# Up to 32 rows of each expert in a small tile of its own, and experts ordered by their number of full tiles

**Profiler page.** One profiled execution on the slowest core, in us unless ns is written; L12 is line 12 of the kernel. 1 busy time (PEld: TensorE's weight loads), 2 busy tenths in 40 slices (PEclk: granted clock), 3 DMA queues, 4 the chain that ended last, 5 costly groups with the idle time before them and its releaser, 6 DMA issues. The chain is left out here.

```text
span 1313.2 us, 21253 instructions
## 1 busy us (share of the span) xinstructions
PE 1199.1 (91%) x6981; PEld 904.3 (69%) x6982; DVE 699.1 (53%) x1195; ACT 579.8 (44%) x861; POOL 206.7 (16%) x164
## 2 busy tenths in 40 slices
PE   5999899999799989969993699999999999999985
PEld 3799777877355658537872577777778877777751
DVE  2457534343466657646546784678531454475237
ACT  3665533110355554323333365678531454475226
POOL 0000000000000000003331213233320022113156
PEclk8899899999899999969996699999999999999987
DMA  9997921249869968975325695999551455687574
GB/s 331 367 329 263 343 98 66 74 154 336 312 210 370 311 220 296 283 225 173 121 101 187 240 342 197 388 387 387 210 222 61 128 212 220 240 322 275 223 266 165
DMA packets 102029, 316.95 MB, mean 241 GB/s; under 512 B 12845, under 2 KB 21533, under 8 KB 95290
## 3 DMA queue, kind: packets, MB, share of 16 engines
q1 hardware_dynamic: 85354, 274.25, 60.0%
q0 software_dynamic: 6432, 23.33, 4.9%
q10 hardware_dynamic: 10176, 18.49, 3.7%
HBM read 281.22 MB, written 101.93 MB: 292 GB/s over the span
## 5 line engine op out<-in xcount | busy, mean ns | idle before, releaser
L2637 POOL TENSOR_TENSOR e_downl<-e_wd,e_downh 128x1024 fp32r<-128x1024 f32 x30 | 77.5, 2602 | 145.4 <-ACT e_downh L2547 145.4
L2547 ACT CAST e_downh<-e_wd 128x1024 fp32r<-128x1024 f32 x64 | 62.3, 1046 | 74.1 <-DMA e_wd<-in_w_exp_down 74.1
L2740 PE MATMUL e_psY<-e_downh,e_hTh 128*128 128x512 f32 x208 | 88.0, 423 | 4.3 <-POOL e_downl L2637 2.4
L2740 PE MATMUL e_psG<-e_gateh,e_xTh 128*128 128x512 f32 x216 | 88.3, 409 | 3.6 <-DVE e_gatel L2661 2.4
L579 PE MATMUL n_psA<-n_wh,u_h 128*128 128x512 f32 (+1 forms) x216 | 88.2, 408 | 0.4 <-DVE n_wl L843 0.4
L2740 PE MATMUL e_psG<-e_uph,e_xTh 128*128 128x512 f32 x216 | 87.7, 406 | 0.0
L2741 PE MATMUL e_psG<-e_gateh,e_xTl 128*128 128x512 f32 x216 | 87.0, 403 | 0.0
L2742 PE MATMUL e_psG<-e_gatel,e_xTh 128*128 128x512 f32 x216 | 86.6, 401 | 0.0
L581 PE MATMUL n_psA<-n_wh,u_l 128*128 128x512 f32 (+1 forms) x216 | 85.7, 397 | 0.0
L580 PE MATMUL n_psA<-n_wl,u_h 128*128 128x512 f32 (+1 forms) x216 | 85.4, 395 | 0.0
L2741 PE MATMUL e_psG<-e_uph,e_xTl 128*128 128x512 f32 x216 | 85.3, 395 | 0.0
(11 more groups left out here) (426 smaller groups left out, 2602.8 us busy)
## 6 DMA issues: line engine op xcount, KB each, us to landing
e_wg<-in_w_exp_gate SPq DMA_DIRECT2D x16, 2048.0 KB
e_wu<-in_w_exp_up SPq DMA_DIRECT2D x16, 2048.0 KB
e_wd<-in_w_exp_down SPq DMA_DIRECT2D x16, 2048.0 KB, 13.4
out_k_s<-in_cache_win_k SPq DMA_DIRECT2D x8, 4088.0 KB, 23.9
out_v_s<-in_cache_win_v SPq DMA_DIRECT2D x8, 4088.0 KB, 34.1
a_wring<-in_w_ada SPq DMA_DIRECT2D x16, 1024.0 KB, 5.1
scratch_y<-e_y ACTq DMA_DIRECT2D x54, 256.0 KB, 5.0
n_wr<-in_w_in SPq DMA_DIRECT2D x20, 512.0 KB, 11.1
```

What stands on the lines that cost most here:

```text
L2547: nc.scalar.copy(w["down"][H_][:, k, :], ew["down"][:, k, :]).then_inc(s_dh.sem, s_dh.unit)
L2637: nc.gpsimd.tensor_tensor(w["down"][L_][:, k, :], ew["down"][:, k, :], w["down"][H_][:, k, :], ALU.subtract).then_inc(s_dp.sem, s_dp.unit)
L2740: nc.tensor.matmul(dst, left[H_], right[H_], start=first, stop=False)
```

**Starting point.**

- median of 3 runs: 1313.5 us (1311.85 to 1316.88)
- span of the profiled execution: 1313.2 us
- TensorE (PE) busy: 1199.1 us, 91%
- TensorE weight loads (PEld) busy: 904.3 us, 69%
- VectorE (DVE) busy: 699.1 us, 53%
- ScalarE (ACT) busy: 579.8 us, 44%
- GpSimd (POOL) busy: 206.7 us, 16%
- HBM read, written: 281.22 MB, 101.93 MB

**Task.**

```python
D_MODEL = 1024; D_EXPERT = 512; N_GROUPS = 4; N_EXP_PER_GROUP = 4; TOP_K_INNER = 2

g_prob = jax.nn.softmax(g_logits, -1)
_, g_idx = lax.top_k(g_logits, 1)
p_group = jnp.take_along_axis(g_prob, g_idx, -1)
e_logits = jnp.take_along_axis(e_logits, g_idx[..., None], axis=2)[:, :, 0]
top_v, top_i = lax.top_k(e_logits, TOP_K_INNER)
w_top = jax.nn.softmax(top_v, -1) * p_group
expert_id = g_idx * N_EXP_PER_GROUP + top_i
comb = jnp.sum(jax.nn.one_hot(expert_id, N_EXPERTS, dtype=F32) * w_top[..., None], axis=-2)
...
for g in range(N_GROUPS):
    hg = jnp.einsum('btd,edf->btef', u, wg[g])
    hu = jnp.einsum('btd,edf->btef', u, wu[g])
    act = jax.nn.silu(hg) * hu * comb[:, :, g, :, None]
    out = out + jnp.einsum('btef,efd->btd', act, wd[g], preferred_element_type=F32)
```

**Change tried.** Every expert first fills tiles of 128 rows and puts up to 32 rows that remain into a small tile of its own; where more than 32 remain, one more full tile takes them and the small tile is empty (its rows are computed all the same). An expert with 32 rows or fewer has no full tile; the first expert always has one. The experts are taken in ascending order of their number of full tiles. The work goes in rounds: each round has one full tile and one small tile, and each round loads a whole set of weights, also where no expert is left for its small tile (expert 0 then stands in). There are as many rounds as full tiles, 16 at least. The small tile multiplies in plain float32 from the raw weights: four matmuls beside each other, each on 32 columns of the array (a "column group") and with its own quarter of the output features. The raw weights must stay until this is done. The buffers that held two tiles hold one now, the loop goes over single rounds, and the special form of the last down projection is gone. Routing has a longer chain on VectorE to sort the experts and to choose the round of each small tile.

```diff
 FE = 512
 KF = FE // P
-SLOT_TILES = 2 * TOK // P + NE + 2
+SMALL = 32
+FULL = (2 * TOK - NE * (SMALL + 1)) // P + NE
+VISITS = FULL + 3
+COLS = FULL + NE
 ALPHA = 2.0 ** 0.25
 EPS = 1e-5
 NEG = -1e30
...
+        st.link(nc.vector.tensor_tensor(cmp[:, :, :], over(count[:, :], NT), under(steps_, NE), ALU.is_gt))
+        st.link(nc.vector.tensor_reduce(full[:, :], cmp[:, :, :], X, ALU.add))
+        st.link(nc.vector.tensor_scalar(full[:, 0:1], full[:, 0:1], 1.0, None, ALU.max))
+        st.after(nc.vector.tensor_scalar(slots_full[:, :], full[:, :], float(P), None, ALU.mult))
+        st.link(nc.vector.tensor_tensor(key[:, :], full[:, :], at["rank"], ALU.mult))
+        st.link(nc.vector.tensor_tensor(key[:, :], key[:, :], numbers, ALU.add))
+        st.link(nc.vector.tensor_tensor(lower_key[:, :, :], under(key[:, :], NE), over(key[:, :], NE), ALU.is_lt))
+        st.after(nc.vector.tensor_tensor(beyond[:, :, :], slotE[:, :, :], over(slots_full[:, :], NTT), ALU.is_ge))
+        st.link(nc.vector.tensor_tensor(lower_key[:, :, :], lower_key[:, :, :], under(full[:, :], NE), ALU.mult))
+        st.link(nc.vector.tensor_reduce(start[:, :], lower_key[:, :, :], X, ALU.add))
+        st.link(nc.vector.scalar_tensor_tensor(out=jump[:, :], in0=start[:, :], scalar=-float(P), in1=at["small"], op0=ALU.mult, op1=ALU.add))
+        st.after(nc.vector.tensor_tensor(jump[:, :], jump[:, :], slots_full[:, :], ALU.subtract))
+        st.link(nc.vector.scalar_tensor_tensor(out=slotE[:, :, :], in0=over(start[:, :], NTT), scalar=float(P), in1=slotE[:, :, :], op0=ALU.mult, op1=ALU.add))
+        st.link(nc.vector.tensor_tensor(beyond[:, :, :], beyond[:, :, :], over(jump[:, :], NTT), ALU.mult))
+        st.link(nc.vector.tensor_tensor(slotE[:, :, :], slotE[:, :, :], beyond[:, :, :], ALU.add))
         st.link(nc.vector.tensor_tensor(pick[:, :, :, :], hot[:, :, :, :],
                                         slotE[:, :, :].rearrange("p e t -> p t e").unsqueeze(1).to_broadcast([P, 2, NTT, NE]), ALU.mult))
         st.link(nc.vector.tensor_reduce(slot[:, :, :], pick[:, :, :, :], X, ALU.add))
         st.link(nc.vector.tensor_scalar(rounded[:, :, :], slot[:, :, :], -(P - 1) / 2, ROUND, ALU.add, ALU.add))
         st.link(nc.vector.tensor_scalar(tile_at[:, :, :], rounded[:, :, :], ROUND, None, ALU.subtract))
...
+    def visiting(v):
+
         st = Steps(v, s_tl)
-        st.after(nc.vector.tensor_copy(route["slot"][:, :, :], slot[:, :, :]))
-        st.link(nc.vector.tensor_tensor(ek[:, :, :], end[:, :].unsqueeze(1).to_broadcast([P, SLOT_TILES, NE]),
-                                        tiles_k.unsqueeze(2).to_broadcast([P, SLOT_TILES, NE]), ALU.is_le))
-        st.link(nc.vector.tensor_reduce(ekr[:, :], ek[:, :, :], X, ALU.add))
-        st.link(nc.vector.tensor_scalar(ekr[:, :], ekr[:, :], float(NE - 1), None, ALU.min))
-        st.after(nc.vector.tensor_copy(route["expert"][:, :], ekr[0:1, :]))
-        st.after(nc.vector.tensor_copy(route["end"][:, :], end[0:1, :]))
-        st.link(nc.vector.tensor_scalar(odd[:, :, :], table[0:1, at_tiles:at_tiles + SLOT_TILES].rearrange("p (i j) -> p i j", j=2)[:, :-1, 1:2],
-                                        end[0:1, NE - 1:NE], None, ALU.is_lt))
-        st.link(nc.vector.tensor_reduce(npair[:, :], odd[:, :, 0], X, ALU.add))
-        st.link(nc.vector.tensor_copy(route["pairs"][:, :], npair[:, :]))
+        over = lambda x, n: x.unsqueeze(2).to_broadcast([P, x.shape[1], n])
+        under = lambda x, n: x.unsqueeze(1).to_broadcast([P, n, x.shape[1]])
+        st.link(nc.vector.tensor_scalar(rounded[:, :, :], tile_at[:, :, :], -float(P * FULL), 0.0, ALU.add, ALU.max))
+        st.link(nc.vector.scalar_tensor_tensor(out=rounded[:, :, :], in0=rounded[:, :, :], scalar=SMALL / P - 1.0, in1=slot[:, :, :],
+                                               op0=ALU.mult, op1=ALU.add))
+        st.after(nc.vector.tensor_copy(route["slot"][:, :, :], rounded[:, :, :]))
+        st.link(nc.vector.tensor_scalar(no_full[:, :], full[:, :], 0.0, None, ALU.is_equal))
+        st.link(nc.vector.scalar_tensor_tensor(out=placed[:, :], in0=no_full[:, :], scalar=FAR, in1=start[:, :], op0=ALU.mult, op1=ALU.add))
+        st.link(nc.vector.tensor_tensor(begun[:, :, :], under(placed[:, :], VISITS), over(visits, NE), ALU.is_le))
+        st.link(nc.vector.tensor_reduce(nbegun[:, :], begun[:, :, :], X, ALU.add))
+        st.after(nc.vector.tensor_tensor(free[:, :], visits, nbegun[:, :], ALU.subtract))
+        st.link(nc.vector.tensor_scalar(turn_f[:, :], nbegun[:, :], -1.0, None, ALU.add))
+        st.after(nc.vector.tensor_copy(route["turn"][:, :], turn_f[0:1, :]))
+        st.link(nc.vector.tensor_tensor_scan(free_rank[:, :], one16[:, :], no_full[:, :], -1.0, ALU.mult, ALU.add))
+        st.link(nc.vector.tensor_tensor(ahead[:, :, :], under(free[:, :], NE), over(free_rank[:, :], VISITS), ALU.is_lt))
+        st.link(nc.vector.tensor_reduce(gap[:, :], ahead[:, :, :], X, ALU.add))
+        st.link(nc.vector.scalar_tensor_tensor(out=gap[:, :], in0=no_full[:, :], scalar=-FAR, in1=gap[:, :], op0=ALU.mult, op1=ALU.add))
+        st.link(nc.vector.scalar_tensor_tensor(out=placed[:, :], in0=gap[:, :], scalar=FAR, in1=placed[:, :], op0=ALU.add, op1=ALU.min))
+        st.link(nc.vector.tensor_tensor(at_visit[:, :, :], under(placed[:, :], VISITS), over(visits, NE), ALU.is_equal))
+        st.link(nc.vector.tensor_tensor(at_visit[:, :, :], at_visit[:, :, :], under(numbers, VISITS), ALU.mult))
+        st.link(nc.vector.tensor_reduce(visit_f[:, :], at_visit[:, :, :], X, ALU.add))
+        st.after(nc.vector.tensor_copy(route["visit"][:, :], visit_f[0:1, :]))
+        st.link(nc.vector.tensor_reduce(total[:, :], full[:, :], X, ALU.add))
+        st.link(nc.vector.tensor_scalar(total[:, :], total[:, :], float(NE), -1.0, ALU.max, ALU.add))
+        st.link(nc.vector.tensor_copy(route["last"][:, :], total[0:1, :]))
         v.sem_inc(s_ready.sem, s_ready.unit)
...
+        def each_round(eng, fn):
+
+            with eng.Fori(1, NE - 1) as t:
+                fn(t)
+            n = eng.value_load(route["last"][0:1, 0:1], min_val=NE - 1, max_val=FULL - 1)
+            with eng.Fori(NE - 1, FULL - 1) as t:
+                with eng.If(t < n):
+                    fn(t)
+            return n
+
+        def turn_of(eng, t):
+            return eng.value_load(route["turn"][0:1, ds(t, 1)], min_val=0, max_val=NE - 1)
+
+        def expert_at(eng, v):
+            return eng.value_load(route["visit"][0:1, ds(v, 1)], min_val=0, max_val=NE - 1)
 
...
+            def load_gate_up(e, v):
+                for j, name in enumerate(("gate", "up")):
+                    sp.wait_ge(s_sg.sem, s_sg.at(v))
+                    sp.wait_ge(s_used[j].sem, s_used[j].at(v))
+                    sp.dma_start(ew["gu"][:, j, :, :], a[f"w_exp_{name}"][ds(e, 1), :, :].rearrange("o (k p) f -> p (o k) f", p=P)).then_inc(s_gu_w[j].sem, s_gu_w[j].unit)
+
+            def load_down(e, v):
+                sp.wait_ge(s_sd.sem, s_sd.at(v))
+                for s in s_used_d:
+                    sp.wait_ge(s.sem, s.at(v))
                 sp.dma_start(ew["down"][:, :, :], a["w_exp_down"][ds(e, 1), :, :].rearrange("o (k p) f -> p (o k) f", p=P)).then_inc(s_d_w.sem, s_d_w.unit)
 
+            def visit(v):
+                e = expert_at(sp, v)
+                load_gate_up(e, v)
+                load_down(e, v)
 
...
-            load_down(NE - 1)
+            with sp.Fori(2, NE) as v:
+                visit(v)
+            n = sp.value_load(route["last"][0:1, 0:1], min_val=NE - 1, max_val=FULL - 1)
+            with sp.Fori(NE, FULL) as v:
+                with sp.If(v <= n):
+                    visit(v)
             for t in range(NT + 1):
...
+            def small_gate_up(v):
+                for s in s_gu_w:
+                    pe.wait_ge(s.sem, s.at(v + 1))
+                pe.wait_ge(s_se.sem, s_se.at(v + 1))
+                need(pe, s_sh, v)
+                need(pe, s_sy, v)
+                for k in range(KD):
+                    for j in range(QUAD):
+                        last = nc.tensor.matmul(small_gu[SMALL * j:SMALL * (j + 1), :], xsT[:, k, :], ew["gu"][:, :, k, j * P:(j + 1) * P],
+                                                start=(k == 0), stop=(k == KD - 1))
+                last.then_inc(s_sg.sem, s_sg.unit)
 
...
+            def small_down(v):
+                pe.wait_ge(s_she.sem, s_she.at(v + 1))
+                pe.wait_ge(s_d_w.sem, s_d_w.at(v + 1))
+                need(pe, s_sy, v)
+                for k in range(KF):
+                    for j in range(QUAD):
+                        last = nc.tensor.matmul(small_y[SMALL * j:SMALL * (j + 1), :], hsT[:, SMALL * k:SMALL * (k + 1)],
+                                                ew["down"][:, k, j * QD:(j + 1) * QD], start=(k == 0), stop=(k == KF - 1))
+                last.then_inc(s_sd.sem, s_sd.unit)
+
+            def rest_of_round(t):
+                small_gate_up(t + 1)
```

(119 more changed lines are left out.)

581 lines of the change are left out of this document (298 added, 283 removed).

**Effect.** Run time went up by 2.4%.

| | before | after |
|---|---|---|
| median | 1313.7 us (1311.85 to 1316.88, 4 runs) | 1342.1 us (1340.79 to 1345.04, 4 runs) |
| ratio to before | | 1.0244, 95% interval 1.0215 to 1.0272 |
| span of the profiled execution | 1313.2 us | 1341.0 us |
| matmul records of the gate, high by high | 216, 27 tiles | 152, 19 rounds |
| HBM read | 281.22 MB | 298.67 MB |

The kernel is 28 us slower by the medians. The ratio and its interval are those on record; the two medians of the table divide to 1.0216, at the lower end of that interval. These lines of the page of the kernel after give the busy time of the engines and, in 40 equal slices of the span, the busy tenths of TensorE, the granted clock in tenths, and the rate of the transfers.

What follows compares the result with a forecast made beforehand. TensorE was taken to bound the changed part: 20.5 rounds of 26.1 us, 535 us against 500, plus 5 us of start, about 40 us slower. Forecast 1350 us, range 1294 to 1396, chance of slower 0.75.

Steps and rivals of the forecast that it cites:

- The cost of a round: Expert loop: one full tile at about 18.4 us, small work about 7.3 us and waits 0.5 us, taken as 26.1 us.
- The number of rounds: Expert loop: six or seven of 16 experts' last tiles hold 32 rows or fewer, leaving about 20.5 rounds from 27 tiles.
- little slack: Weight loads every round: 6.3 MB in 26 us, 240 GB/s, enough, though each raw buffer must be free first.
- 535 us after against 500 before: Expert loop: 20.5 rounds of 26.1 us after the change, against 27 full tiles at about 18.4 us before.
- 5 us of later start: Before the expert loop: 5 us added for the start; the longer routing was said to add a few us.
- Small work all on TensorE's path: Every round: small matmuls 6.7 us, about 7.3 with transposes, plus 0.5 for waits; 160 us over 20.5 rounds, all on TensorE.

**Why the prediction was right.**

The forecast was 1350 us and slower; measured were 1342.1 us. It was right in sign, and it hit the size by luck: the sum behind it holds two errors of about 40 us that cancel.

**The cost of a round: right for the steady part.** The forecast put 26.1 us on a round with one full and one small tile, from 18.4 us for a full tile, 7.3 for the small work, sized from other column-group matmuls of the kernel before, and 0.5 for waits (these three add up to 26.2). The thirteen rounds in the middle took 25.95 us on average. The small gate and up projection took 3.66 us and the small down 1.93 us, together 5.6 us where 6.7 were forecast. Small transposes and waits took the rest of a round over a full tile of 18.1 us, 2.2 us where 1.1 were forecast, so here too two errors of 1.1 us cancel.

**The number of rounds: 19, not 20.5.** The forecast of 20.5 was estimated from the empty places of the last tiles. Eight full tiles were saved, not six or seven: worth 39 us at 26.1 us a round. With this alone the stage would have been 19 rounds of 26 us, 494 us.

**What is missing: the start and the skipped rounds.** The forecast said of the weight loads that they have little slack because each raw buffer must be free first. That named the mechanism and gave it no time of its own. The first four rounds took 141 us where the steady rate gives 104. In three of them, rounds 1 to 3, one expert follows another with one full tile each, and the one raw buffer of the up weights makes a cycle: load, small gate and up, hidden rows, first down half, split, and only then the next load, 31.3 us from load to load. Moving that one split ahead of the wait for the first half of the down projection (in round 2 from 29.1 to 18.8 us after the round's start), with nothing else changed, took these rounds to 26.2 to 26.6 us and the kernel from 1342.1 to 1321.1 us. Some 9 us of the 16 won in these rounds were idle time of TensorE and 7 us its clock, granted at 0.91 before the move and 1.00 after it. The same move let ScalarE start its next work on the gate earlier; how the gain divides between this and the shorter cycle is not shown. In the very first round TensorE waited 4.2 us for the small rows of the second expert, whose number comes out of the longer routing chain, and 6.4 us for the hidden rows; doing the first up projection before the small rows, with the splits and table loads reordered to fit, took it from 45.7 to 36.6 us. Near the end TensorE went through nine loop rounds that are skipped, 7.3 us; with a bound that leaves one to skip, it is 0.6 us and the kernel 1333.3 us. The first four rounds and the skipped ones are 44 us above the steady rate.

**The sums side by side.** Forecast: 535 us after against 500 before, and 5 us of later start, for the longer routing. Measured from the first gate to the last down matmul: 533 us (749.3 to 1282.3) against 513 (740.2 to 1253.4), and 9 us of later start; from there to the end the two kernels differ by 1 us. The 535 fits only by cancellation. The 500 was 13 us too low: a tile took 19.0 us of this stretch and not 18.4, with waits of 9 us in it and a clock of 0.94 from the last gate on. Of the later start the routing is only 1 to 2 us, read at the first tile's transposes; the rest is the first small tile's transposes, gate and up, which stand ahead of the first gate for some 8 us and which the forecast had counted in its rounds. No run took that start apart.

**Small work all on TensorE's path: half right.** With the small matmuls cut to one step of eight and of four, which takes 88 us of matmul time away, the kernel took 1327.1 us, only 15 us less. The waits for the hidden rows grew from 15.9 to 46.6 us and the mean granted clock fell from 0.936 to 0.903. Only with the up split moved as well did leaving them out give 35 us (1321.1 to 1286.5), nearly all of it in rounds in which no new expert is split (25.4 to 21.4 us) and ahead of the first gate (4.5 us). Rounds 1 to 3 became longer, from at most 26.6 to at most 28.8 us. So where an expert is split the small matmuls stand where TensorE would otherwise wait.

**The main cause of the outcome.** The kernel is slower because of the first four rounds: they take 37 us more than the steady rate, which is more than the whole loss. 20 us of it are in the very first round, with its waits for rows, and 17 us in the three that follow, in the cycle of the one raw buffer. In the steady part the change wins: 18 rounds at 25.95 us would be 18 us less than the 26 tiles of 18.66 us that they replace, first to last gate. The 37 us extra of the first four rounds, the 7 us of skipped rounds and the 9 us of later start, less 7 us at the very end, turn it into 28 us more. The margin was thin because a round costs 7.3 us more than a full tile of 18.1 us: 19 rounds at 7.3 us pay 139 of the 147 us that eight tiles of 18.4 us save, also where an expert has no rows left.

The change also took one of the two sets of tile buffers away, and no run put it back. Between the first gate and the end of its loop TensorE waited 7.4 us in all in the kernel before and 45 us in the one after, 7.3 of these at the skipped rounds; how much of this a second set would save stays open. The Trainium skill says in "Trainium Kernel Development and Optimization", Best Practices, "Double-buffer for performance: Overlap DMA with compute". No run here has a second buffer for raw weights, so no trace shows what it would give; what the runs show is that freeing the one raw buffer earlier took its cycle from 31.3 to 26.6 us.

With the early split, the other first round, the short bound, no loads and small matmuls in rounds without a small tile of their own, and the high-by-high products of the down projection first, the changed kernel took 1294.0 us, 0.9874 of the time of the kernel before. So the idea can win, once the order of the queues, the skipped rounds and the empty small tiles are dealt with. The last of these edits was not tried on the kernel before, which has no wait for the low part of the hidden rows in its loop. Sorting the experts was worth nothing in time: without it the kernel took 1343.1 us.

**What to carry to other kernels.**

When a raw buffer gets a second reader, follow it once round its cycle (load, all readers, free, next load) and compare that with the round; here an edit of a few lines in the order of two queues was worth 21 us. Time the steady rounds and the first ones apart: a change can win in the middle and lose at the start, and the mean of both hides it. Taking work off a busy engine gives its time back only in the rounds where that engine does not wait for something else.

**What the runs showed of the hardware.**

Skipping rounds of a loop is not free: TensorE stood idle for 7.32 us over nine skipped rounds and 0.57 us over one, 0.84 us each. The Trainium skill has a rule in "Runtime: NRT & Kernel Launch", Instruction fetch mechanics: a taken branch whose target is outside the current window of instructions has to fetch it first. The gap would fit that, but no run here tells a fetch from the branches themselves.

Four column groups do run beside each other in plain float32, if the number of passes below is right: 32 small matmuls of 256 columns took 3.66 us, 0.46 us for each step of four. The Trainium skill says in "TensorEngine Tiling (Array Packing)", Tiling Modes, that tiles operate independently, and in "FP8 and Floating Point Precision", TensorE Precision Notes, that true FP32 makes four passes. By that page eight steps of four passes of 256 columns at 2.4 GHz are an estimate of 3.4 us, and all 32 one behind the other would be 13.7 us; the trace agrees with the first within 7%.

Idle gaps cost twice, once as idle time and once as clock. Behind the gap of 7.32 us nine matmuls took 3.96 us, and behind one of 0.57 us the same nine took 2.20. Rounds 1 to 3, with waits of about 3 us for the hidden rows, had a granted clock of 0.91; with these waits at 0.27 to 0.67 us they had 1.00. With the small matmuls left out of the kernel after, and gaps in most rounds, it was 0.903 over the whole span against 0.936.
